# A trunk layer of a streaming encoder: the second norm's transposes moved from TensorE to the DMA queues, and one product moved ahead of the output projection

### Which function is being tuned?

```python
h  = rms_norm(x, norm1_g)
u_a, v_a, x_b, g_a, g_b = split(h @ w_in)          # widths 1024, 1024, 512, 1024, 1024
y_a = gelu(u_a) * (W_s @ layer_norm(gelu(v_a)) + b)  # per block of 128 tokens
y_b = s5_mixer(x_b)                                # complex state space, then GELU and a GLU
merged = sigmoid(g_a) * (y_a @ w_branch_a) + sigmoid(g_b) * (y_b @ w_branch_b)
x  = x + merged @ w_out
h2 = rms_norm(x, norm2_g)
x  = x + (silu(h2 @ w_ffn_gate) * (h2 @ w_ffn_up)) @ w_ffn_down
out = rms_norm(x, norm_f_g)
```

### Which lines change?

The second norm's blocks are no longer transposed by TensorE and copied by ScalarE. ScalarE issues a DMA transpose for each, straight into `hTb`, and the gate product waits for the four transposes. The next tile's `xB` moves from behind the third and fourth block of the output projection to ahead of it, and its evictions on ScalarE move ahead of the second norm's squares. The `v` evictions (`v_gelu`) all stand behind the four issues. The weights of `xB` are loaded ahead of those of `wo` (in the first tile, between the two halves of `wo`).

```diff
-OUT_ORDER = (("wo", 0), ("wo", 1), ("wo", 2), ("n", 0), ("wo", 3), ("n", 1), ("xB", 0), ("n", 2), ("v", 0), ("n", 3),
-             ("v", 1), ("v", 2), ("v", 3))
+OUT_ORDER = (("xB", 0), ("wo", 0), ("wo", 1), ("wo", 2), ("wo", 3), ("v", 0), ("v", 1), ("v", 2), ("v", 3))
...
-            take(tt, "wo", 0)
             if tt:
-                take(tt, "wo", 1)
-            if tt < LAST:
+                if tt < LAST:
+                    load(tt + 1, "wB")
+                take(tt, "wo", 0)
+            else:
+                take(tt, "wo", 0)
                 load(tt + 1, "wB")
-            if tt == 0:
-                take(tt, "wo", 1)
+            take(tt, "wo", 1)
...
-                elif what == "n":
-                    transpose_norm(n_norm2(tt, b))
...
-            pe.wait_ge(A_ev, on_pe(n_norm2(tt, 3)))
+            for b in range(4):
+                pe.wait_ge(L_hT2[b], 16 * (tt + 1))
...
+        def norm2_turn(tt, b):
+
+            s, c = rows_ready(n_norm2(tt, b))
+            a.wait_ge(s, c)
+            a.dma_start_transpose(out=hTb[:, :, b * 128:(b + 1) * 128], in_=hb[:, b, :]).then_inc(L_hT2[b], 16)
...
+            if tt < LAST:
+                own_xB_out(tt + 1)
             for b in range(3):
                 norm2_square(tt, b)
             if tt:
-                norm_out(n_norm2(tt, 0), hTb, E_u, NF * tt)
+                a.wait_ge(E_u, NF * tt)
             else:
-                norm_out(n_norm2(tt, 0), hTb, V_s, s_start(8))
+                a.wait_ge(V_s, s_start(8))
+            norm2_turn(tt, 0)
             norm2_square(tt, 3)
-            norm_out(n_norm2(tt, 1), hTb)
+            for b in range(1, 4):
+                norm2_turn(tt, b)
             if tt < LAST:
-                own_xB_out(tt + 1)
-            norm_out(n_norm2(tt, 2), hTb)
-            if tt < LAST:
-                v_gelu(tt + 1, 0)
-            norm_out(n_norm2(tt, 3), hTb)
-            if tt < LAST:
-                for b in range(1, 4):
+                for b in range(4):
                     v_gelu(tt + 1, b)
```

More of the change, by code:

```diff
@@ L256, in build_program @@
     L_hT = [sem(f"L_hT{b}") for b in range(4)]
+    L_hT2 = [sem(f"L_hU{b}") for b in range(4)]
     L_x = [[sem(f"L_x{s}{b}") for b in range(4)] for s in range(2)]
@@ L298, in n_norm2, with rows_free @@
         return NPN + (8 if tt < LAST else 4) + 8 * tt + b
-    def on_pe(n):
+    def rows_free(n):
         if n < NPN + 4:
[L303 to L312, removed]
+            return E_n, n + 1
+        if n >= n_norm2(LAST, 0):
+            return L_hT2[n - n_norm2(LAST, 0)], 16 * NTILES
+        tt, b = divmod(n - NPN - 4, 8)
+        return ((L_hT if b < 4 else L_hT2)[b % 4], 16 * (tt + 1))
     def rows_ready(n):
@@ L439, in build_program @@
             count_bank(("mB", tt, m), V_mB, 8 * tt + m + 1)
-        for h in range(2):
+        if tt == 0:
+            count_load(("wo", tt, 0), E_wo, 8 * tt + 7)
+        if tt < LAST:
+            count_load(("wB", tt + 1), E_x, 4 * (NTILES + tt + 1) + 4)
+        for h in range(0 if tt else 1, 2):
             count_load(("wo", tt, h), E_wo, 8 * tt + 6 + h + 1)
         if tt < LAST:
-            count_load(("wB", tt + 1), E_x, 4 * (NTILES + tt + 1) + 4)
             count_v_loads(tt + 1)
@@ L448, in build_program @@
                     count_bank(("wo", tt, b, h), V_x1, 8 * tt + 2 * b + h + 1)
-            elif what == "n":
-                count_bank(("n", n_norm2(tt, b)), A_ev, on_pe(n_norm2(tt, b)))
             elif what == "v" and tt < LAST:
@@ L1110, in norm_out @@
             b = n % 4
-            a.wait_ge(E_n, on_pe(n))
+            a.wait_ge(E_n, n + 1)
             if s_free is not None:
@@ L1532, in turned_back @@
             if q == 0:
-                v.wait_ge(E_n, on_pe(n_norm2(tt - 1, 3) if tt else n_norm1(0, 3)))
+                if tt:
+                    for b in range(4):
+                        v.wait_ge(L_hT2[b], 16 * tt)
+                else:
+                    v.wait_ge(E_n, n_norm1(0, 3) + 1)
             v.wait_ge(V_s, at(0))
```

### What did one profiled run look like?

How to read it: one execution, slowest core, us unless ns; L and a number is a source line. 1 busy time by engine, 2 the same in 40 slices (tenths; PEclk the granted TensorE clock), 3 DMA queues, 4 the chain that set the end, 5 groups by cost and what they waited for, 6 DMA issues and landing times.

```text
span 2157.8 us, 33428 instructions; the slowest of 8 cores (2137.4 to 2157.8 us)
## 1 busy us (share of the span) xinstructions
PE 1939.5 (90%) x10756; PEld 925.3 (43%) x10756; DVE 1133.7 (53%) x2083; ACT 645.1 (30%) x1103; POOL 246.9 (11%) x389
## 2 busy tenths in 40 slices
PE   2557565878999999999999999999999999999897
PEld 1334322333444444444444444444444444444443
DVE  7837766616255644655364627471738164725412
ACT  5653222231142213231323132412241134213210
POOL 5752010110010000100010001000110011000000
PEclk9787788889999999999999999999999999999999
DMA  8995896989766456545655457446653664354432
GB/s 198 190 201 133 132 221 131 251 170 229 227 223 186 147 166 224 172 151 171 210 192 170 142 188 218 157 149 193 224 175 111 202 231 160 137 182 170 148 131 102
DMA packets 196951, 383.89 MB, mean 178 GB/s; under 512 B 140976, under 2 KB 141360, under 8 KB 165424
## 3 DMA queue, kind: packets, MB, share of 16 engines
q1 hardware_dynamic: 191744, 348.19, 51.4%
q0 software_dynamic: 5040, 33.56, 10.0%
HBM read 351.57 MB, written 62.13 MB: 192 GB/s over the span
## 4 chain that ended last, share of the span: by engine, by line
PE 74%; DVE 11%; DMA 6%; issue 5%; ACT 2%; POOL 1%; SPq 1%; DVEq 0%; ACTq 0%; POOLq 0%
PE ps L906 14%; PE ps L1065 14%; PE ps L1048 13%; PE ps L1041 13%; PE ps L1022 5%; PE ps L834 4%; PE ps L843 4%; DMA arena<-w_f 3%; DVE arena L1745 2%; DVE arena L1741 2%; DVE arena L1320 2%; PE ps L896 1%; PE ps L1002 1%; ACT arena L1085 1%; DMA arena<-xt_d 1%
## 5 line engine op out<-in xcount | busy, mean ns | idle before, releaser
L906 PE MATMUL ps<-arena 128*128 128x512 bf16 x1536 | 345.4, 383 | 15.9 <-ACT arena L1163 8.9
L1048 PE MATMUL ps<-arena 128*128 128x512 bf16 x1408 | 335.9, 382 | 14.5 <-DMA arena<-w_f 14.5
L1041 PE MATMUL ps<-arena 128*128 128x512 bf16 x1408 | 336.9, 383 | 8.4 <-DMA arena<-w_f 6.9
L1065 PE MATMUL ps<-arena 128*128 128x512 bf16 x1408 | 305.2, 379 | 0.0
L1085 ACT ACTIVATE arena<-arena 128x1024 bf16<-128x1024 f32 x160 | 169.0, 1057 | 317.5 <-DVE arena L1680 250.1
L714 POOL TENSOR_TENSOR arena<-arena 128x1 f32<-128x1 f32 x160 | 51.0, 319 | 1629.9 <-ACT arena L1085 1433.0
L906 PEld LDWEIGHTS ps<-arena 128*128 128x128 bf16 x1536 | 149.4, 99 | 195.6 <-issue 27.7
L1294 ACT ACTIVATE arena<-ps 128x512 f32<-128x512 f32 x176 | 104.4, 597 | 427.5 <-PE ps L1041 406.0
L1760 DVE TENSOR_TENSOR arena<-arena,ps 128x512 bf16<-128x512 f32 x176 | 119.8, 685 | 186.3 <-PE ps L1048 176.0
L1048 PEld LDWEIGHTS ps<-arena 128*128 128x128 bf16 x1408 | 138.2, 98 | 184.3 <-issue 20.8
L1065 PEld LDWEIGHTS ps<-arena 128*128 128x128 bf16 x1408 | 137.3, 98 | 164.5
(11 more groups left out here) (149 smaller groups left out, 2019.1 us busy)
## 6 DMA issues: line engine op xcount, KB each, us to landing
arena<-w_d SPq DMA_DIRECT2D x193, 1024.0 KB, 6.3
arena<-w_f POOLq DMA_DIRECT2D x24, 1024.0 KB, 16.8
w_d<-arena SPq DMA_DIRECT2D x23, 1024.0 KB, 15.3
arena<-w_d SPq DMA_DIRECT2D x35, 512.0 KB, 5.7
arena<-x_prev SPq DMA_DIRECT2D x32, 512.0 KB, 11.9
arena<-x_own SPq DMA_DIRECT2D x32, 512.0 KB, 6.5
out<-arena SPq DMA_DIRECT2D x32, 512.0 KB, 2.9
arena<-w_d SPq DMA_DIRECT2D x16, 768.0 KB, 7.2
```

Source lines behind the costliest of these rows:

```text
L906: t = pe.matmul(bank(key), w[:, k, i * 128:(i + 1) * 128], hTa[:, k, :], start=(k == 0), stop=(k == 7))
L1041: t = pe.matmul(bank(key), w[:, k, ff * 128:(ff + 1) * 128], hTb[:, k, :], start=(k == 0), stop=(k == 7))
L1048: t = pe.matmul(bank(key), w[:, k, ff * 128:(ff + 1) * 128], hTb[:, k, :], start=(k == 0), stop=(k == 7))
L1065: t = pe.matmul(bank(("d", tt, h, b)), act[:, f, b * 128:(b + 1) * 128], w[:, fi, :], start=(f == 0), stop=(f == NF - 1))
```

### How fast was the old version?

| what | value |
|---|---|
| median of 3 runs | 2169.47 us (2156.49 to 2180.83) |
| profiled execution, its time | 2159.77 us |
| its span on the slowest core | 2157.8 us |
| TensorE busy | 1939.5 us, 90% of the span |
| DVE, ScalarE, GpSimd busy | 53%, 30%, 11% |
| chain that ended last | TensorE 74%, DVE 11%, DMA 6% |
| weight load of 1 MB, issue to landing | 6.3 us median |
| DMA transpose of one norm block, issue | 1.24 us median, 28 of them |

### What was predicted before the run?

TensorE was taken as the bound; 2.3 us net gain in each of six tiles (14 us), less 6 in the first and 1 in the last, gave 7 us less. Predicted 2161 us, 8 times in 10 between 2143 and 2178.

### Did it help?

Slower: a run takes 1.7% more time than it did.

The changed kernel took 2211.2 us in the median of four runs against 2167.84 us before. The ratio is 1.0168, with a 95% interval of 1.0114 to 1.0222. One of its four runs was disturbed and is not in the ratio.

The account below looks back on a forecast made before the run.

Parts of the forecast that it names:

- The gain, 3.5 us of TensorE time per tile: On TensorE, per tile: 1.8 us of transposes removed and the 1.7 us wait before the output projection hidden.
- The delay of the `v` chain behind the issues: First GELU at about 6.0 us, first SiLU 3.4 us later, state-space product waits 1.2 us for its second PSUM bank.
- The transposes land at about 8 us; no wait there: Before the gate product: last transpose lands 3.2 us after issue, while the `v` product keeps TensorE busy 13.8 us.
- The strongest way to slower: Transposes landing at 10.8 us: gate product waits 1.8 us per tile, first tile stalls longer, 2182 us; chance slower 0.11.
- The first tile, 6 us worse: Input-product weights issued at 410.11 need 6.3 us or more, weight casts lose 3.4 us; with the gains, 6 us worse.
- The forecast 3.4 us for weight casts issued behind the `v` chain: In the first tile, weight casts issued behind the `v` chain lose 3.4 us.
- The last tile, 1 us worse: In the last tile no `v` product hides the transposes: about 1 us worse.

### Why was the prediction wrong?

The prediction was 2161 us and no change within 1%; the kernel became 1.7% slower.

**Main cause.** ScalarE issues the four DMA transposes ahead of the GELUs of `v` in its program, and what stands behind an issue there starts only when the issue is done: in the fourth tile of the slowest core the last issue ended at 1161.89 and the first GELU started at 1162.11. An issue takes 1.23 us with no other transfer beside it, but the last two took 5.26 us in that tile, with weight loads and chunk transfers (the state-space input, written out and read back) under way. So the first GELU starts 8.0 to 10.6 us after the output projection in the middle tiles, the chain of the four `v` blocks ends late, the first SiLU and the first product on DVE come after it, and TensorE waits for PSUM banks before the state-space product, some 24 us behind the first GELU. With SyncE issuing the same transposes instead, a middle tile took 220.3 us against 225.7 us, the last tile 172.4 against 176.6, and the kernel was 0.6% faster than before (ratio 0.9939, 0.9917 to 0.9961); there the load of the next weights also stands behind the transposes.

**The gain, 3.5 us of TensorE time per tile (no transposes on TensorE, no wait before the output projection): right.** With SyncE issuing, a middle tile is 3.4 us shorter than before (223.7 to 220.3). That the sum fits so closely is in part luck: the early input product alone, with the transposes on TensorE, gave 2.1 us (223.7 to 221.6) where 1.7 was forecast, so the transposes gave 1.3 us where 1.8 was forecast, with 0.3 us of waits for their landing left in the mean.

**The delay of the `v` chain behind the issues, forecast to cost 1.2 us per tile: this is the step that failed. Its mechanism was right and its size wrong.** The change ate the 3.4 us and cost 2.1 us more, so the term measures 5.4 us (225.7 less 220.3).
- *The issues.* They were taken at 1.24 us each, the median of SyncE's in the kernel before, where no load ran beside them in the middle tiles. With SyncE's loads held back until the transposes had landed, the issues took 1.23 us, the first GELU started at 6.2 us (6.0 was forecast), and a middle tile took 222.9 us: the stretch was worth 2.8 us. The profile before held a sign of it, in the longest of SyncE's 28 issues (ns, min, median and max), which stands in the first tile:

```profile
L657 SPq DMA_TRANSPOSE arena<-arena x28: 1217/1240/7112, 390.7 to 1769.5; - x28
```

- *DVE's order.* The other 2.6 us (222.9 to 220.3) remain with short issues, where 1.2 was forecast. The chain was followed to the first SiLU but not through DVE: there the last normalisation of `v` stands ahead of the first product of the feed-forward part. In the run with the loads held back the first two SiLUs were done at 1172.08 (1171.00 and 1.08), that normalisation at 1173.02 (1172.21 and 0.81), and the state-space product started at 1173.87. The step from run to run also changes which loads run beside the transposes, so its 2.6 us are not cleanly the order's alone.
- *The clock.* The prediction put nothing on it. In the mean middle tile the granted clock stood at its lower level for 2.8 us after the waits, against 0.1 us before, 0.6 us with the loads held back and 0.1 us with SyncE issuing. At half the clock that is about 1.4 of the 5.4 us, an estimate; it is part of the two sizes above and not beside them.

**"The transposes land at about 8 us; no wait there": wrong, yet not the main cause.** On the slowest core the median from issue to landing was 7.8 us, not 3.2; the last transpose landed 14.7 us after the output projection in the mean middle tile, and TensorE waited 1.5 us for it, beside 2.7 us for PSUM banks. But the two waits stand in for one another. The slowest core's third tile, which waited for no transpose, took 227.4 us, and its fourth, which waited 3.80 us for one and then for no bank, took 225.5 us. The landing alone set the time in three of the 48 middle tiles, where the state-space product came later than 24.5 us after the first GELU. And with the DMA transposes kept but the input product back behind the output projection, no core had a wait for a transpose in any middle tile, and the middle tiles still took 225.7 us. The strongest way to slower had named this landing; the time came out on that side mostly by another path.

The Trainium skill's page "DMA: Bandwidth & Descriptors", section "Issuing engines are not separate DMA queues", says that DMAs from different engines run on the same 16 DMA engines and interleave, and that issuing from several saves only the issuing time, usually small beside the transfer. The trace fits the first half: on the slowest core of each run the median to landing was 3.2 us with SyncE's loads held back and 7.8 us with them beside the transposes. The second half would mislead here: the issuing time was the loss.

**The first tile, 6 us worse: right in sign, too small.** It lost 10.8 us. The forecast had TensorE wait some 6.3 us for the input product's weights; it waited 11.6 us in the mean and 15.67 us on the slowest core, whose SyncE is held 24.00 us by the first norm's own transposes among the casts and copies of that tile and issues the weights only at 418.80. With the input product first and the second norm's transposes on TensorE the first tile lost 10.1 us, so this is in the main the early input product. The forecast 3.4 us for weight casts issued behind the `v` chain were not measured by themselves.

**The last tile, 1 us worse: too small, by the same price of an issue.** It lost 4.9 us, and only 0.7 us when SyncE issued, with each issue at 1.22 to 1.29 us and the last landing 7.9 us after the output projection. There is no `v` product in that tile, so the landing is on TensorE's path, and ScalarE's third issue took 5.1 to 8.0 us on the eight cores.

Added up by the measured terms: 10.8 + 6 x 2.1 + 4.9 = 28 us, where the forecast was 6 - 14 + 1 = 7 us less. The middle tiles are some 26 of the 35 us between the two.

Left open: how a transfer under way stretches an issue. It needs no other issue at the same time. In the last tile SyncE's weight loads were all issued by 2048.93 on the slowest core, the last of them landed at 2056.68, and ScalarE's third issue ran from 2051.01 to 2056.51. Whether the chunk transfers of the middle tiles add to it was not tried by itself.

### What carries over to other kernels?

A DMA issue is an instruction of the engine that issues it: price it by the transfers that are under way at that moment, and look for what stands behind it in that engine's program. Put it on an engine with nothing urgent behind it; the same change gained 0.6% with SyncE issuing, the next weights behind the transposes, and lost 1.7% with ScalarE issuing. And follow a delayed chain to the instruction that TensorE waits for, through every engine's order; the longest wait listed (here for the transposes) need not be the one that sets the time.

### What did the hardware show beyond what was expected?

- The issue of one 128 x 1024 DMA transpose took 1.23 us with the queues quiet, up to 5.5 us in the changed kernel's slowest core, 8.0 us on another, and 31.78 us once, in the first tile of the run with the input product back at its old place, where casts and copies of the weights are under way. What stood behind it in ScalarE's program waited for all of it. The Trainium skill's page "Perfetto Trace Analysis", section "DMA Instruction — HWDGE (DVE, Sync)", says that the profiled window of such an instruction ends when the sequencer is free for the next one; the trace agrees, with the issues ending at 1161.89 and the next GELU starting at 1162.11.
- A short wait of TensorE cost more than its length. After the 3.80 us before the gate product of the changed kernel's fourth tile, on its slowest core, the granted clock fell to its lower level, 1.2 GHz, for 3.4 us; the first 16 matmuls took 5.14 us (1170.70 to 1175.84), against 3.45 us for the next 16 at the full clock (to 1179.29). The busy time by stretch of that core shows the granted clock in the eighth column, as a share of the full clock, 2.4 GHz, and a mean of both levels in its second row:

```profile
1166.00:1170.60 4.60, 0.90 (x5) 0.20 (x2) 0.81 (x1) 2.42 (x6) 0.58 (x2) 1.00 0.75 285
1170.60:1175.80 5.20, 5.10 (x16) 2.02 (x17) 1.40 (x4) 1.99 (x5) 0.74 (x2) 0.67 1.01 412
1175.80:1182.00 6.20, 6.20 (x30) 2.84 (x29) 1.40 (x4) 2.85 (x8) 0.74 (x2) 1.00 0.02 7
```
